# Eight-core hybrid encoder layer: K, V and memory projections with the tokens as stationary operand, and a new order of the projection units

### What is the reference?

```python
z = rmsnorm(x, g_attn) @ w_in                       # 2048 -> 3*1024 + 512 + 2*512
q_a, k_a, v_a, q_m, x_b, g_b = jnp.split(z, SPLITS, axis=-1)
q_a, k_a, q_m = (rmsnorm per head of 128)           # 8 heads A, 4 heads M
mem_k, mem_v = jnp.split(rmsnorm(mem, g_mem) @ w_mem_kv, 2, axis=-1)   # 256 memory tokens
o_a = band attention(q_a, k_a, v_a, relative bias)  # 8 heads
o_m = softmax_attend(q_m, mem_k, mem_v, 0.0)        # 4 heads
xc = causal_dwconv(x_b); h = rg_lru(xc); o_b = h * gelu(g_b)
x = x + concat(o_a, o_m, o_b) @ w_out
up = causal_dwconv(rmsnorm(x, g_ffn) @ w_up)        # 2048 -> 2*6144
val, gt = jnp.split(up, 2, axis=-1)
x = x + (gelu(gt) * val) @ w_down                   # 6144 -> 2048
```

### What does the change do?

The weights of K and V of the memory and of the frames come as wide tiles (four rows of 128 by 512 columns, four heads at a time), and the tokens are the stationary operand: a tile of 128 tokens against 512 columns, with one sum bank for each token tile. The order of the units is v_m, k_m, v_a (heads 0 to 3), q_m, q_a, the four x_b units, k_a (0 to 3), g_b, k_a (4 to 7), q_a, v_a (4 to 7). Values come out with tokens on partitions and are scaled by ScalarE straight out of the bank; keys are scaled, squared, summed per head and normalised with tokens on partitions and then transposed. The attention of heads 0 to 3 runs under the second k_a unit, that of heads 4 to 7 under the second v_a unit, and the values of those last four heads under the output projection. The scaling of x by its gain and its split move from GpSimd to ScalarE and VectorE, under the tiles of k_m and of the first v_a unit; the sum of the memory's squares moves from GpSimd to VectorE. The first weight tile comes in four pieces, and the first loads are issued one behind the other. The places of the feed-forward tiles are laid out anew.

```diff
-UNITS = ([("mem_k", m, 1) for m in range(HM)] + [("mem_v", m, 1) for m in range(HM)]
-         + [("q_m", 0, 4), ("g_b", 0, 4), ("q_a", 0, 4), ("q_a", 1, 4)] + [("x_b", j, 1) for j in range(RT)]
-         + [(kind, h, 1) for h in range(HA) for kind in ("k_a", "v_a")] + [("out", 0, KT)])
+UNITS = ([("v_m", 0, G4), ("k_m", 0, G4), ("v_a", 0, G4), ("q_m", 0, G4), ("q_a", 0, G4)]
+         + [("x_b", j, 1) for j in range(RT)]
+         + [("k_a", 0, G4), ("g_b", 0, G4), ("k_a", 1, G4), ("q_a", 1, G4), ("v_a", 1, G4), ("out", 0, KT)])
...
-IN_MEM, IN_X_LOW, IN_GATES, IN_OPEN, IN_ROWS = (4, 5), (6, 7), 8, (9, 11, 12), 10
-RAW_TURN = list(IN_MEM) + [IN_GATES, *IN_OPEN, IN_ROWS, 0, 1] + list(IN_X_LOW) + [2, 3]
+IN_MEM, IN_X, IN_GATES, IN_ROWS, OPEN = (4, 5), (6, 7, 8), 9, 10, (11, 12)
+RAW_TURN = list(OPEN) + list(IN_MEM) + [IN_GATES, IN_ROWS, 0, IN_X[0], 1, IN_X[1], IN_X[2], 2, 3]
...
+                load_memory(0)
+                for n in range(FIRST_PIECES):
+                    some = slice(n * WIDE, (n + 1) * WIDE)
+                    sp.dma_start(raw_of(0)[:, some], source(0)[:, some]).then_inc(first_in[n], 16)
+                load_memory(1)
+                sp.wait_ge(mem_in[0], 16)
+                load(1)
+                sp.wait_ge(first_in[FIRST_PIECES - 1], 16)
+                load_memory(2)
+                sp.wait_ge(mem_in[1], 16)
                 load(2)
+                sp.wait_ge(tile_in[RAW[1]], 16)
+                load_memory(3)
+                load(3)
                 sp.dma_start(par[:, PAR_FIRST:], params[:, PAR_FIRST:]).then_inc(params_rest_in, 16)
+                load(4)
+                load(5)
                 for g in range(KT // G4):
                     some = slice(g * G4, (g + 1) * G4)
                     sp.dma_start(x[:, some, :], xT[:, some, :]).then_inc(x_in[g], 16)
-                    if g < 2:
-                        load(3 + g)
-                for c in range(RAW_X + 1, 2 * RAW_X):
+                    load(6 + g)
+                for c in range(6 + KT // G4, FIRST_TILE[U["x_b", 0]]):
                     load(c)
...
-                for s in range(KT // 2):
-                    some = slice(2 * s, 2 * s + 2)
-                    pool.wait_ge(squared, KT // 2 + s + 1)
-                    nc.gpsimd.tensor_tensor(x[:, some, :], x[:, some, :], along(cols("g_attn", 2 * s, 2), [P, 2, SLOTS]),
-                                            ALU.mult).then_inc(x_scaled, 1)
...
+                def beside(u, n, sixth):
...
+                    first = HM + TILES_4 * (u == LAST_V)
+                    if u in (U["k_a", 1], LAST_V):
+                        if n == 0 and sixth < 4:
+                            turn_keys(U["k_a", int(u == LAST_V)], sixth)
+                        elif (n, sixth) == (0, 4):
+                            turn_rows(u - 1)
+                        if n < 3 and sixth == 5 or (n, sixth) == (3, 4):
+                            scores(first + n)
+                        if n and sixth == 2:
+                            turn_probs(first + n - 1)
+                    if u == U["k_a", 1] and n and sixth == (4 if n < 3 else 3):
+                        values(first + n - 1)
...
+                def wide_tile(u, n):
...
+                    def product(t, k, rows, w, start=False, stop=False):
+                        some = slice(OWN_AT, SLOTS) if kind in BY_ROW else slice(t * P, (t + 1) * P)
+                        return mm(sum_bank(u, t)[0:ROWS if kind in BY_ROW else P, :], rows[:, G4 * n + k, some],
+                                  w[:, k * WIDE:(k + 1) * WIDE], start=start, stop=stop)
...
+                    for s, t in enumerate(order):
+                        if n == 0:
+                            begin_sum(u, t)
+                        if s:
+                            beside(u, n, s)
+                        high_products(t)
+                    pe.wait_ge(tile_low, high_count(c))
+                    for t in range(tokens):
+                        if tokens == 4 and t % 2 == 0:
+                            beside(u, n, 4 + t // 2)
+                        ins = low_products(t)
+                    ins.then_inc(tile_used, 1)
...
+                    if (kind, g) == ("v_a", 0):
+                        if n < 3:
+                            square_x(2 * n + 2)
+                            square_x(2 * n + 3)
+                            for k in range(G4):
+                                high_x(G4 * (n + 1) + k)
...
+                def low_x(k):
+
+                    dve.wait_ge(x_high, k + 1)
+                    vec.scalar_tensor_tensor(x_l[:, k, :], x[:, k, :], col("g_attn", k), x_h[:, k, :].bitcast(F32),
+                                             ALU.mult, ALU.subtract).then_inc(x_low, 1)
...
+                    for t in range(n):
+                        for h in range(TILES_4):
+                            some = z_tok[:, key_slot(u, t), h * P:(h + 1) * P]
+                            ins = vec.tensor_scalar(some, some, k_inv[:, t, h:h + 1], None, ALU.mult)
+                        ins.then_inc(keys_normed, 1)
```

More of the change, by code:

```diff
@@ L95 @@
 TILES_1 = FIRST_TILE[-1]
-KEYED = ("mem_k", "k_a")
-TURNED = ("mem_v", "v_a")
+STEPS_X = [(u, n) for u in range(U_OUT) for n in range(UNITS[u][2])]
 BY_ROW = ("q_m", "g_b", "q_a")
[L101 to L107, removed]
+ROW_UNITS = [u for u in range(U_OUT) if UNITS[u][0] in BY_ROW]
@@ new lines, with token_tiles, bank_of @@
+NORMED_ROWS = [u for u in ROW_UNITS if UNITS[u][0] != "g_b"]
+K_UNITS = [u for u in range(U_OUT) if UNITS[u][0] in ("k_m", "k_a")]
+V_UNITS = [u for u in range(U_OUT) if UNITS[u][0] in ("v_m", "v_a")]
+WIDE_X = {("k_m", 0): 0, ("v_m", 0): 1, ("q_a", 0): 2, ("q_a", 1): 3, ("k_a", 0): 4, ("k_a", 1): 5, ("v_a", 0): 6,
+          ("v_a", 1): 7, ("q_m", 0): 8, ("g_b", 0): 9}
+def token_tiles(u):
+    return {"v_m": MT, "k_m": MT, "k_a": SLOTS // P, "v_a": SLOTS // P}.get(UNITS[u][0], 1)
+def bank_of(u, t):
+    kind, i, _ = UNITS[u]
+    return {"v_m": t, "k_m": MT + t, "q_m": 0, "g_b": 0, "q_a": 1 - i, "x_b": (2 + i) % 4}.get(kind, t)
@@ new lines @@
+SUMS = [(u, t) for u in range(U_OUT) for t in range(token_tiles(u))]
+BANK_USE = {what: sum(bank_of(*w) == bank_of(*what) for w in SUMS[:n]) for n, what in enumerate(SUMS)}
+BANK_USES = [sum(bank_of(*w) == b for w in SUMS) for b in range(4)]
+EARLY = {what: n for n, what in enumerate(w for w in SUMS if w[1] < token_tiles(w[0]) - 1)}
+KEYS = [(u, t) for u in K_UNITS for t in range(token_tiles(u))]
+KEY = {what: n for n, what in enumerate(KEYS)}
+MEANS = ["mem"] + KEYS[:MT] + ["cols", "x"] + [("gate", j) for j in range(RT)] + KEYS[MT:]
@@ L108 @@
 MEAN = {what: n for n, what in enumerate(MEANS)}
[L109 to L113, removed]
+TURNS = [("rows", U["q_m", 0]), ("rows", U["q_a", 0])] + [(what, a) for a in range(HM) for what in ("probs", "values")]
+TURNS += [("rows", U["g_b", 0])] + [(what, HM + h) for h in range(TILES_4) for what in ("probs", "values")]
@@ L114 @@
+TURNS += [("rows", U["q_a", 1])] + [("probs", HM + TILES_4 + h) for h in range(TILES_4)]
+TURNS += [("values", HM + TILES_4 + h) for h in range(TILES_4)]
 TURN = {what: n for n, what in enumerate(TURNS)}
[L117 to L133, removed]
@@ L267, in encoder @@
         mem_squares = over("mem_squares", [P, 4, 2 * N_MEM], rec_at)
[L268 to L272, removed]
+        x_sums = place.take("x_sums", [P, 2 * SLOTS])
+        x_sum = x_sums[:, 0:SLOTS]
+        mem_sums = over("mem_sums", [P, 2 * N_MEM], q_at)
+        place = Place(rec_at, REC_SIZE)
+        k_t = place.take("k_t", [P, TILES_4, KEYS_A])
+        place.at = v_at = rec_at + 4 * 6 * SLOTS
+        v = place.take("v", [P, A_TILES, WIDE])
         x = over("x", [P, KT, SLOTS], x_low_at)
@@ L328, in encoder @@
         tile_used = sem("tile_used")
-        x_low_used = sem("x_low_used")
+        first_in = [sem(f"first_in{n}") for n in range(FIRST_PIECES)]
+        sum_ready = sem("sum_ready")
+        sum_read = [sem(f"sum_read{n}") for n in range(4)]
         params_in = sem("params_in")
@@ L437, in heads, with key_slot, high_count, wait_sum @@
             return ap.rearrange("p (m n) -> p m n", m=TILES_4)
[L439 to L446, removed]
+        def key_slot(u, t):
+            return t if UNITS[u][0] == "k_a" else SLOTS // P - MT + t
+        def high_count(c):
+            return c + FIRST_PIECES
+        def wait_sum(engine, u, t):
+            if (u, t) in EARLY:
+                engine.wait_ge(sum_ready, EARLY[u, t] + 1)
+            else:
+                engine.wait_ge(tile_used, FIRST_TILE[u + 1])
+        def wait_keys(engine, u):
+            engine.wait_ge(mean_read, MEAN[u, token_tiles(u) - 1] + 1)
+        def wait_values(engine, u):
+            for t in range(token_tiles(u)):
+                engine.wait_ge(sum_read[bank_of(u, t)], BANK_USE[u, t] + 1)
+        def sum_bank(u, t):
+            return sum_banks[bank_of(u, t)]
         def raw_of(c):
@@ L482, in source @@
                 def source(c):
```

(258 more changed lines are left out.)

811 lines of the change are left out of this document (374 added, 437 removed).

### Where does the old version spend its time?

How to read it: one execution, slowest core, us unless ns; L and a number is a source line. 1 busy time by engine, 2 the same in 40 slices (tenths; PEclk the granted TensorE clock), 3 DMA queues, 4 the chain that set the end, 5 groups by cost and what they waited for, 6 DMA issues and landing times.

```text
span 883.5 us, 10190 instructions; the slowest of 8 cores (876.8 to 883.5 us)
## 1 busy us (share of the span) xinstructions
PE 835.9 (95%) x3878; PEld 569.6 (64%) x3878; DVE 698.4 (79%) x760; ACT 576.5 (65%) x634; POOL 125.9 (14%) x117
## 2 busy tenths in 40 slices
PE   2898999899999999999998999999999999999988
PEld 1897547677787777886555566666666666555554
DVE  4897998778445544528879899999999998988988
ACT  6464795686323342425777878778778777777774
POOL 4744874101110111200000000000000000000000
PEclk9998999999999999999999999999999999999999
DMA  8884998222322332988899999999999999999994
GB/s 261 266 281 158 329 317 216 80 85 73 113 74 98 103 113 66 295 297 292 286 327 312 330 344 345 338 330 347 342 340 327 346 348 337 333 343 349 336 336 180
DMA packets 34796, 229.56 MB, mean 260 GB/s; under 512 B 4836, under 2 KB 5372, under 8 KB 8052
## 3 DMA queue, kind: packets, MB, share of 16 engines
q1 hardware_dynamic: 32364, 223.97, 74.6%
q0 software_dynamic: 2384, 4.94, 2.6%
HBM read 227.37 MB, written 3.00 MB: 261 GB/s over the span
## 4 chain that ended last, share of the span: by engine, by line
PE 65%; DVE 16%; DMA 9%; ACT 6%; issue 3%; SPq 0%; ACTq 0%; DVEq 0%
DMA w_raw<-in_w_down 7%; PE part L815 7%; PE part L816 7%; DVE w_low L1294 7%; PE part L821 7%; PE mean L893 4%; PE part L893 4%; PE score_pair L948 4%; PE score_pair L944 4%; PE score_pair L943 4%; PE turned_bank L948 3%; ACT w_high L989 3%; PE turned_bank L944 3%; PE turned_bank L943 3%; PE mean L897 2%
## 5 line engine op out<-in xcount | busy, mean ns | idle before, releaser
L1294 DVE TENSOR_TENSOR w_low<-w_raw,w_high 128x2048 fp32r<-128x2048 f32 x204 | 470.6, 2324 | 61.7 <-ACT w_high L989 59.3
L989 ACT CAST w_high<-w_raw 128x2048 fp32r<-128x2048 f32 x204 | 383.6, 1906 | 74.4 <-PE part L821 25.1
L815 PE MATMUL part<-x_h,w_high 128*128 128x512 f32 x288 | 120.5, 418 | 0.0
L816 PE MATMUL part<-x_l,w_high 128*128 128x512 f32 x288 | 112.9, 392 | 0.0
L943 PE MATMUL turned_bank<-w_high,x_h 128*72 128x512 f32 x192 | 75.8, 395 | 1.3 <-ACT w_high L989 1.2
L943 PE MATMUL score_pair<-w_high,x_h 128*72 128x512 f32 x192 | 76.0, 396 | 0.0
L944 PE MATMUL score_pair<-w_high,x_l 128*72 128x512 f32 x192 | 75.6, 394 | 0.0
L944 PE MATMUL turned_bank<-w_high,x_l 128*72 128x512 f32 x192 | 75.6, 394 | 0.0
L821 PE MATMUL part<-x_h,w_low 128*128 128x512 f32 x288 | 72.4, 398 | 0.0
L815 PEld LDWEIGHTS part<-x_h,w_high 128*128 128x128 f32 x288 | 54.5, 189 | 15.0 <-issue 4.1
L664 POOL DMA_DIRECT2D out_f_conv<-f_last x1 | 0.5, 546 | 444.7 <-ACT f_last L1232 444.7
(11 more groups left out here) (253 smaller groups left out, 1317.6 us busy)
## 6 DMA issues: line engine op xcount, KB each, us to landing
w_raw<-in_w_up SPq DMA_DIRECT2D x96, 1024.0 KB, 18.8
w_raw<-in_w_down SPq DMA_DIRECT2D x48, 1024.0 KB, 24.7
w_raw<-in_w_in SPq DMA_DIRECT2D x20, 1024.0 KB, 5.0
w_raw<-in_w_wide SPq DMA_DIRECT2D x16, 1024.0 KB, 6.6
w_raw<-in_w_out SPq DMA_DIRECT2D x16, 1024.0 KB, 9.9
w_raw<-in_w_mem SPq DMA_DIRECT2D x8, 1024.0 KB, 10.4
x<-in_xT SPq DMA_DIRECT2D x4, 1024.0 KB, 16.4
mem<-in_memT SPq DMA_DIRECT2D x4, 512.0 KB, 11.6
```

The costliest lines, as they stand in the source:

```text
L815: mm(out, w_h[:, w], high[:, k, :], start=k == 0, stop=False)
L816: mm(out, w_h[:, w], low[:, k, :], start=False, stop=False)
L989: nc.scalar.copy(high_of(c)[:], raw_of(c)[:]).then_inc(tile_high, 1)
L1294: vec.tensor_tensor(low_of(c)[:], raw_of(c)[:], high_of(c)[:].bitcast(F32), ALU.subtract).then_inc(tile_low, 1)
```

### How fast was the old version?

| | |
|---|---|
| time, median of 3 | 891.39 us (891.19 to 891.91) |
| the profiled execution | 885.3 us, span 883.5 us |
| spans of the eight cores | 876.8 to 883.5 us |
| PE matmul busy | 835.9 us (95%) |
| VectorE / ScalarE / GpSimd busy | 698.4 / 576.5 / 125.9 us |
| read from HBM | 227.37 MB, 261 GB/s over the span |

### What was predicted before the run?

Projections shrink to 367 us, paced by TensorE products, row-tile loads and the x_b chain; 480 us behind them, with DMA 100% and VectorE 95% busy, stay. Span 847 us, hence 855 us, between 835 and 876 us.

### What happened to the run time?

Change in run time: -0.76%.

The changed kernel takes 885.74 us (median of 7 runs, 882.91 to 887.67) where the kernel before takes 891.91 us beside it: a ratio of 0.9924, 95% interval 0.9909 to 0.9939. It is faster by 6 us, not by the 36 us of the forecast. The profiled execution took 887.63 us with a span of 885.8 us on the slowest core. So its profile, with a span of 883.5 us, comes from a quicker occasion than the time of 891.91 us.

What follows compares the result with a forecast made beforehand.

Steps and rivals of the forecast that it cites:

- The step that failed: Rows q_m and q_a: eight tiles at about 3 us, a load at 340 GB/s, ending at 126 us.
- The memory units: Start of the projections: 384 products of 256 (55 us) become 192 of 512 (44 us), ending near 58 us.
- the first v_a unit: After the memory units: 192 products, 44 us, ending at 102 us.
- The first product: Start of the memory units: from 25 us to near 14 us, with the first weight tile in pieces.
- The x_b units with the first k_a: After the query rows: 11 + 4 x 15.3 + 33 us, rounds keeping their ScalarE-VectorE chain, ending at 231 us.
- The gate unit g_b: Between the two k_a units: 12 us.
- The second k_a: After g_b: 56 us, as some 3 us a head remain without the mean's product.
- The last v_a unit: End of the projections: 56 us, ending at 367 us.
- The second q_a: Between the second k_a and the last v_a unit: 12 us.
- What stands behind the projections: Output projection and feed-forward: stays at 480 us, so the projections' saving arrives at the end nearly whole.
- From span to time: Whole kernel: a span of 847 us, hence a time of 855 us.
- The named danger: Attention chain not fitting under an 11 us tile: eight tiles lose 48 us, time 903 us; slower had chance 0.06.

### Why was the prediction wrong?

The forecast was 855 us, 36 us less than before; measured were 885.74 us, 6 us less. The direction was right, the size was not.

**The main cause.** The query row units q_m and q_a, whose tiles are used up in under 3 us each, and the first tile of the recurrence input x_b waited for weight loads that two other groups of transfers held up. With the copies of the position tables started some 50 us later and the five small loads (gate weights, cached memory keys and values, masks) issued earlier, and nothing else altered, the ratio to the kernel before went from 0.9924 to 0.9762: 14 us of the 31 us that the forecast missed. One by one, the later tables gave 8 us and the earlier small loads 7 us.

**The step that failed.** The sum let the eight row tiles of q_m and q_a go at about 3 us each, a load at 340 GB/s, 24 us in all, and the x_b units follow at once. On the slowest core it took 44 us from the end of the first v_a unit to the first x_b product. With both collisions taken away it takes 28 us there, 104.6 to 132.8 us. The rate of 340 GB/s was read from the feed-forward part, where every load that is issued is a weight tile; here the DMA engines were 99% busy at 167 GB/s from 100 to 110 us. The sum has no term for what GpSimd does next, once work is taken from it: its table copies move from 139 to 95 us, into a stretch that wants a tile in under 3 us. Nor has it one for the five small loads, which are issued just ahead of the first x_b tile.

Between 95 and 150 us the software queue, which carries the table copies, took 20.1% of the sixteen engines for 1.61 MB, the hardware queue of the weights and small loads 57.9% for 10.65 MB: per byte 2.3 times as much. 581 packets of that stretch are under 512 bytes, and 248 on the same core with the copies later. The Trainium skill, page DMA: Bandwidth & Descriptors, section Specifications, puts the least transfer for full rate at 512 bytes; the trace is in line with it, but no run tells packet size from other traits of these copies. The same page, section Issuing engines are not separate DMA queues, says that transfers issued by different engines interleave on the same sixteen DMA engines; the trace agrees: with GpSimd's copies moved away and nothing else altered, the median landing of a wide weight tile on that core fell from 16.3 to 5.8 us.

**A second price of the wait.** TensorE did 1.48 us of work between 120 and 130 us, its granted clock there is 0.50, and the first twelve products after the wait take 4.36 us instead of 2.8 us. That is the 1.2 GHz level; with both collisions gone TensorE is busy for 7.6 us of that stretch at a granted clock of 1.00. The Trainium skill, page TensorE: Matmul & The Clock Gate, section Part 1, says that a gate halves the clock according to how busy the array has lately been; the trace agrees.

**The other terms of the sum, on the slowest core.** The memory units were forecast to end at 58 us and ended at 60.2 us, the first v_a unit at 102 us and ended at 106 us: near. But the way to the first of these rests on two misreadings of the kernel before. It took 25 us for the start of the first product, which is only where the chain comes to TensorE, and 142 ns for a product of 256 columns, which is one row of the chain; a later row of the same line, at 36.32 us, has 16 of them in 1.91 us, 119 ns each. The first product came at 14.0 us before and comes at 9.9 us after, where 14 us was forecast. At 119 ns the 384 products of before are an estimated 46 us, and the 192 wide ones are 44 us: the wider products by themselves save little, and that this term came out near its size is in part luck.

The x_b units with the first k_a: 105 us forecast, 107 us measured. The gate unit g_b: 12 us forecast, 15.4 us measured, with a wait of 6.6 us for a load in it; with both collisions gone it takes 13.4 us and has no such wait. The second k_a: 56 us forecast, 55 us measured. The last v_a unit: 56 us forecast, 51.5 us measured. The second q_a: 12 us forecast, 20.4 us measured, and it stays at 19.6 us with both collisions gone and a third place for the high (rounded) parts of the weights, so neither loads nor places explain it. By the chain, ScalarE and VectorE reach the casts and subtractions of these short tiles late, behind keys and the softmax of the head before; the order of that work was not changed in a run, so this is argued from the trace.

**What stands behind the projections.** It was forecast to stay at 480 us and took 486 us. The output projection took 53 us from the last v_a product (52 us before): its first tile follows at once, and then TensorE waits 2.5 us for the probabilities of the last head. The feed-forward part behind its last product took 433.5 us, where it took 428.4 us before, and it moved 336 to 338 GB/s on the eight cores, where before it was 339 to 342. The same feed-forward code took 428 to 431 us at 339 to 342 GB/s in the six kernels that are the changed one with small edits to loads and places. So between 2.5 and 5.6 of these 6 us go with how fast that one execution loaded; why it loaded slower, no run shows. What the projections gain arrives at the end: with the copies later, the small loads earlier and two more places for weight tiles, the end of the projections moved 20 us forward and the span 23 us, 3 us of it in a quicker feed-forward part.

**From span to time.** The forecast added 8 us from span to time, 847 to 855 us. In every run whose spans are on record, before and after, the two lie 1.7 to 1.9 us apart; the 8 us are mostly the distance between the profiled execution of the kernel before (885.3 us) and its timed runs (891.39 us), which are another occasion. In spans the forecast missed by 39 us (847 against 885.8), and this step hid part of it.

**The named danger.** It was that a head's chain would not fit under a tile and cost 48 us. It fits: in the second k_a unit four heads took 55 us together with its 44 us of products.

**What stays open.** Of the 31 us missed, the loads are 14 us by the ratio to the kernel before; by the times as they stand, 885.74 and 865.3 us, they would be 20 us, but the kernel before was itself 6 us apart on the two occasions. With both collisions gone the span of the slowest core is 863.8 us, 17 us over the 847 of the sum: the second q_a is 8 us over its term, what stands behind the projections 5 us, the first row units 4 us and the start 3 us, and the last v_a unit 5 us under it. No run took one of these away, and a third place for the high parts left the time where it was (0.9756 against 0.9762).

### What carries over to other kernels?

When work is taken from an engine, look at what stands next in its program: whatever it issues now starts earlier, and a group of copies that held up no load in the chain at 139 us cost 8 us at 95 us. Price a stretch of short tiles with the load rate of that stretch, with everything that is in flight there, and not with that of the best stretch of the kernel. Edits that remove different waits of a chain can add up, and edits that remove the same one do not: the later copies (8 us) and the earlier small loads (7 us) were 14 us together, and two more places for weight tiles, 10 us by themselves, added nothing to these 14 us.

### What did the runs show of the hardware?

In the profiled execution of the changed kernel each pair of cores (0 and 1, 2 and 3, and so on) has one core at 868 to 871 us and one at 880 to 886 us. With the table copies later all eight lie within 5.8 us, and with only the small loads moved they still go from 856.9 to 867.6 us, so the spread goes with the copies. Which core of a pair is the later one is not the same from run to run, and in some runs both are (882.5 and 882.8 us). Why the two share unevenly, no run shows.
